# First feed-forward block: modulation weight pieces between w3 and w2 of a pair in the ring's list

### What does this kernel compute?

```python
mod = jax.nn.silu(c) @ ada_w[l] + ada_b[l]            # ada_w[l]: 1024 x 6144
sh_m, sc_m, g_m, sh_f, sc_f, g_f = jnp.split(mod, 6, axis=-1)
...
x = x + g_m[:, None, :] * y
hn = adaln(x, ffn_norm_g[l], sh_f, sc_f)
f = (jax.nn.silu(hn @ w1) * (hn @ w3)) @ w2           # w1, w3: 1024 x 2816, w2: 2816 x 1024
x = x + g_f[:, None, :] * f
```

### Which lines change?

Within each pair of the first feed-forward block the entries of the modulation weights move from ahead of w1 to between w3 and w2. The entries themselves, their number and their readers stay; each gets another number, and so another buffer of the ring. The last feed-forward block of the kernel uses the same function without modulation pieces, so its list is as it was.

```diff
--- before.py
+++ after.py
@@ -227,10 +227,10 @@
 
     def ffn(w1, w3, w2, o3, ff, beside=()):
         for c0 in range(0, ff, CW):
+            cols(w1, c0, CW)
+            cols(w3, o3 + c0, CW)
             for args in share(beside, c0 // CW, BESIDE) if c0 // CW < BESIDE else ():
                 ada(*args)
-            cols(w1, c0, CW)
-            cols(w3, o3 + c0, CW)
             st.add((0, CT, D, w2.rearrange("(k p) n -> p k n", p=P)[:, c0 // P:c0 // P + CT, :]))
 
     for i in range(KT):
```

### What does the profiler show before the change?

One profiled execution on the slowest core, in us unless ns is written; L12 is line 12 of the kernel. 1 busy time (PEld: TensorE's weight loads), 2 busy tenths in 40 slices (PEclk: granted clock), 3 DMA queues, 4 the chain that ended last, 5 costly groups with the idle time before them and its releaser, 6 DMA issues. The chain is left out here.

```text
span 2208.3 us, 38183 instructions
## 1 busy us (share of the span) xinstructions
PE 2048.2 (93%) x16548; PEld 1437.5 (65%) x16549; DVE 690.7 (31%) x1260; ACT 463.2 (21%) x930; POOL 0.2 (0%) x4
## 2 busy tenths in 40 slices
PE   7999999999988989999988889987998999799998
PEld 4787878877876664455623236632566886588887
DVE  2684324326632020121122121121214654621112
ACT  1333000023332111121122211121213215620001
POOL 0000000000000000000000000000000000000000
PEclk8999999999998999999999999999999999999999
DMA  9664576736336978879989999989994491033450
GB/s 374 223 229 153 203 290 231 269 122 222 118 131 255 380 288 286 300 269 372 358 353 405 410 405 377 378 326 405 387 390 151 153 312 51 16 118 134 153 172 20
DMA packets 222190, 562.24 MB, mean 255 GB/s; under 512 B 12856, under 2 KB 112072, under 8 KB 212296
## 3 DMA queue, kind: packets, MB, share of 16 engines
q1 hardware_dynamic: 217184, 552.35, 68.1%
q10 hardware_dynamic: 4840, 7.35, 1.0%
HBM read 558.60 MB, written 1.06 MB: 253 GB/s over the span
## 5 line engine op out<-in xcount | busy, mean ns | idle before, releaser
L1734 PE MATMUL ps<-ring,experts_xg 128*32 128x256 f32 (+1 forms) x6144 | 303.3, 353 | 24.6 <-issue 15.2
L1348 PE MATMUL ps<-hT,ring 128*128 128x256 f32 x1408 | 315.1, 383 | 9.7 <-DMA ring<-in_ffn_w 9.1
L1348 PEld LDWEIGHTS ps<-hT,ring 128*128 128x128 f32 x1408 | 268.6, 192 | 53.4 <-DMA ring<-in_ffn_w 12.9
L1734 PEld LDWEIGHTS ps<-ring,experts_xg 128*32 128x32 f32 x6144 | 196.9, 110 | 125.6 <-issue 28.7
L2042 DVE TENSOR_TENSOR experts_h<-experts_h,experts_u 128x1024 f32<-128x1024 f32 (+1 forms) x64 | 67.0, 1088 | 594.5 <-ACT experts_h L1975 594.5
L1726 PE MATMUL ps<-ring,experts_xg 128*64 128x512 f32 (+1 forms) x768 | 157.3, 546 | 34.4 <-DMA ring<-in_moe_w 26.7
L1361 PE MATMUL ps<-ffn_h,ring 128*128 128x256 f32 x704 | 159.0, 379 | 0.0
L1361 PEld LDWEIGHTS ps<-ffn_h,ring 128*128 128x128 f32 x704 | 133.7, 190 | 18.1
L655 PE MATMUL ps<-hT,ring 128*128 128x256 f32 (+1 forms) x704 | 141.0, 387 | 3.2 <-PEq L354 2.9
L1726 PEld LDWEIGHTS ps<-ring,experts_xg 128*64 128x64 f32 x768 | 52.1, 136 | 135.5 <-issue 84.8
L1793 PE MATMUL ps<-ring,experts_hT 128*32 128x256 f32 x2304 | 132.0, 379 | 1.4 <-issue 1.2
(11 more groups left out here) (437 smaller groups left out, 2198.2 us busy)
## 6 DMA issues: line engine op xcount, KB each, us to landing
ring<-in_moe_w SPq DMA_DIRECT2D x336, 1024.0 KB, 7.6
ring<-in_ada_w SPq DMA_DIRECT2D x48, 1024.0 KB, 7.4
ring<-in_w_in SPq DMA_DIRECT2D x33, 1024.0 KB, 7.2
ring<-in_ffn_w SPq DMA_DIRECT2D x33, 1024.0 KB, 10.3
ring<-in_w_ada SPq DMA_DIRECT2D x24, 1024.0 KB, 7.0
ring<-in_w_up SPq DMA_DIRECT2D x22, 1024.0 KB, 5.0
ring<-in_w_out SPq DMA_DIRECT2D x12, 1024.0 KB, 6.9
ring<-in_w_down SPq DMA_DIRECT2D x11, 1024.0 KB, 4.8
```

Source lines behind the costliest of these rows:

```text
L1348: mm = pe.matmul(up(i, j), w[:, k, (i % CT) * P:(i % CT + 1) * P], K.hT[:, k, :], start=(k == 0), stop=(k == KT - 1))
L1734: mm = pe.matmul(K.ps[32 * j:32 * j + 32, 4 + a // 512, a % 512:a % 512 + cw], xg[:, k, 32 * t:32 * t + 32], w[:, kk, cw * c:cw * (c + 1)] ...
```

### What were the times without the change?

| | |
|---|---|
| time, median of 3 runs | 2211.09 us (2209.76 to 2217.57) |
| the profiled execution's own time | 2210.13 us |
| its span in the profile | 2208.3 us |
| granted TensorE clock, mean | 0.983 |
| TensorE matmul busy | 2048.2 us (93%) |
| VectorE busy | 690.7 us (31%) |
| ScalarE busy | 463.2 us (21%) |
| bytes moved by DMA | 562.24 MB, 255 GB/s in the mean |
| the first feed-forward block | about 220 to 470 us |

### Faster or slower?

Faster: a run takes 0.66% less time than it did.

| | before | after |
|---|---|---|
| time, median of 6 runs each | 2214.96 us (2209.76 to 2219.56) | 2198.36 us (2196.39 to 2202.43) |
| ratio after / before | | 0.9934, 95% interval 0.992 to 0.9949 |
| the profiled execution's own time | 2210.13 us | 2198.16 us |
| span in the profile | 2208.3 us | 2196.4 us |
| TensorE matmul busy | 2048.2 us | 2044.8 us |

A forecast was written before the change was run, and what follows sets the result against it. The prediction took TensorE to bound the first feed-forward block, waiting only for w1. Waits of 9.1 us, clock 1.5 + 1.8 us and 0.1 us per short wait, together 12.8, off 2211.1 gave 2198.3 us; predicted 2199, 8 in 10 between 2194 and 2207.

The forecast's parts named there:

- That nothing but w1 held TensorE up, and that this would go: First feed-forward block: TensorE waits for no engine, only for w1, 9.1 us over six pairs; all six waits go.
- That w1 would be issued about ten microseconds ahead of its pair: First feed-forward block: at the head of the burst, w1 gets the slot freed about ten microseconds before the pair starts.
- That w2 would land in time although it now stands last: First feed-forward block: w2, behind at most 4 MB, lands about 10 us into the pair; first reader about 18 us in.
- That VectorE had room for later pieces: First feed-forward block: pieces reach VectorE 10 us later; one with two accumulators takes 4.7 us; no new wait comes.
- The feared way to a slower kernel: First feed-forward block: w2 or late pieces delay h, costing 2 us more than waits give back in nine pairs; about 2216 us.
- the waits: First feed-forward block: TensorE's six waits for w1 ahead of a pair's first matmul, 9.1 us together, all to go.
- The sum: First feed-forward block: 9.1 us of waiting, 1.5 + 1.8 us of lower clock, 0.1 us more per short wait; together 12.8 us.
- The clock's part: Behind the block's two long waits: 32 matmuls took 8.58 and 8.86 us against 7.07 us; 1.5 + 1.8 us go.
- The time forecast, 2199 us: Whole kernel: 2211.1 less 12.8 us is 2198.3 us, predicted as 2199 us; faster by over 0.5% had chance 0.60.
- That everything behind would move up unchanged: Behind the first feed-forward block: bytes and matmuls stay, and everything moves up by the 12.8 us gained.

### Why was the prediction right, and by how much its terms were off?

**The cause.** The kernel became faster (2214.96 to 2198.36 us, ratio 0.9934, interval 0.992 to 0.9949) because in the first feed-forward block w1 no longer travels behind up to 3 MB of modulation pieces. In the third pair w1 landed 11.5 us after its issue with three pieces ahead of it, and 5.3 us after with none. TensorE waited 9.1 us in six pairs for w1 before, and not at all after. The block (from its first matmul to the end of its last down product) went from 249.85 to 236.24 us. It is shown from both sides. With the list in its old order but only an eighth of each piece's bytes loaded, w1 was issued at the same moment and landed 5.7 us after it in the third pair, all waits were gone and the block took 236.23 us. With the pieces between w1 and w3, w3 was the late one and the block took 257.27 us. Some 3 of the 9.1 us were longer than the place behind the pieces alone makes them: the last of the sixteen parts of w1 straggled behind the others, by 1.6 us in the sixth pair and by 0.2 to 1.0 us in three more (an estimate from the trace's marks of completion). A w1 that lands 4.9 us ahead of its reader, as in the third pair after the change, hides that too.

**That nothing but w1 held TensorE up, and that this would go**: right. After the change TensorE was busy for all 236.24 us of the block, at a granted clock of 1.00.

**That w1 would be issued about ten microseconds ahead of its pair**: right. In the third pair it went out at 249.44 us and the pair started at 259.61 us. The median landing time of a feed-forward weight fell from 10.6 to 6.5 us.

**That w2 would land in time although it now stands last**: right for this kernel; no matmul waited for it. In the third pair it was forecast to land about 10 us into the pair and to be read about 18 us in. It was issued at 258.11 us, landed at 270.4, 10.8 us into the pair, and was first read at 276.87, 17.3 us in.

**That VectorE had room for later pieces**: right, and it was the claim with the least behind it. The forecast had the pieces 10 us later; in the third pair each landed 7.7 us later, reckoned from the block's start. VectorE did wait up to 5.0 us for a piece, but h came behind ScalarE's gate as before. How much room there was, the experiment with the pieces behind w2 shows: VectorE then stood still for up to 17 us, TensorE waited 12.0 us for h in six pairs, and the kernel was slower than before by 0.5% (interval 0.33 to 0.67%). The feared way to a slower kernel, late pieces that hold back h, was real one place further down the list. Its price was worked out loosely in the prediction: 2 us more than the waits give back, in each of nine pairs, is 18 us on top of 2211, or about 2229 us. The 2216 us given there are 18 us on top of 2198, with waits and dips both given back.

**The sum**, 9.1 us of waits, 3.3 us of lower clock behind the two long ones and 0.4 us behind the four short ones, together 12.8 us: measured in the block 13.6 us, inside the interval of the timed difference (11 to 18 us). The term that was too small is the waits. Laid start against start of the same matmuls in both traces, the six waits had pushed TensorE back by 10.0 us, the slow matmuls behind the two long ones by 3.3 us and those behind the four short ones by 0.3 us; the column of idle time counts from the modelled end of the last matmul and so leaves out a little of each wait. The clock's part was argued from two rows and then shown: with two and three matmuls put into the long waits and w1 as late as before, the 32 matmuls behind took 7.17 us instead of 8.58 and 8.86 us.

**The time forecast, 2199 us**, against 2198.36 measured: met so closely in part by luck. The sum was taken off 2211.09 us, the median of three executions. Six executions of the same kernel gave 2214.96 us, and ten others 2213.55. The start was some 2 to 4 us too low and the gain, about 15 us by the ratio, some 2 us larger than forecast, and the two misses cancel. The 13.6 us of the block are all of it that the traces show; the rest lies within the spread of the executions.

**The clock itself.** In the kernel before, the granted clock over the matmuls behind the two long waits was 0.82 and 0.80 of 2.4 GHz, the mean of a part at 1.2 GHz and the rest at 2.4; behind the waits up to 1.73 us it didn't fall. Not every long wait brings it: with the pieces between w1 and w3 the matmuls behind a wait of 3.05 us ran at 1.00. The Trainium skill, "TensorE: Matmul & The Clock Gate", section "HAM oscillation — how this bites in real kernels", describes waits for DMA that send the array back to its slow clock; the trace agrees in kind, with 1.5 and 1.8 us more for 32 matmuls behind idle stretches of 2.58 and 3.23 us.

**That everything behind would move up unchanged**: right; from the block's end to the kernel's the trace has 1738.47 us before and 1738.62 us after.

### What carries over to other kernels?

In a weight ring that is filled in list order, look at each entry's time between issue and need, not at the mean bandwidth (here 232 GB/s in the block before, far from the 400 that bursts reached). Count the megabytes ahead of it in the queue: here each cost 2 to 3 us of landing time. An entry that the busiest engine needs next should open a burst and not close it; entries for an engine with slack can go last, but only as far back as that engine's own deadline allows, since one place further cost 21 us here. And a wait of 2 to 4 us on TensorE can cost 1.4 to 1.8 us more than it shows, through the clock behind it.

### What did the runs show of the hardware?

- The loads of one burst landed one behind the other, in the order of their issue. Before the third pair of the kernel before, three pieces and w1 were issued within 1.4 us, at 247.87, 248.26, 248.73 and 249.21, and took 4.9, 7.0, 9.0 and 11.5 us to land; a 1 MB load of this block with nothing ahead of it took 4.7 to 6.6 us. The fourth landed 3.0 us behind the third, and with more in the queue most loads of this block landed 2.5 to 3.0 us behind the one ahead. A load in this block never landed ahead of one issued before it, in any of the seven traces. The Trainium skill, "DMA: Bandwidth & Descriptors", section "Queues, rings and completion order", says that each engine takes descriptors in ring order but that a later one may finish its write sooner. The first agrees with these landings; of the second no run here shows a case.
- One straggling part holds back a whole load. In the kernel with the pieces between w1 and w3, fifteen of the sixteen parts of the second pair's w3 had landed at 243.4 us, and the last came at 245.0; w2 behind it had fifteen at 245.9 and the last at 247.5. In the kernel before, the sixth pair's w1 had fifteen at 329.3 and the last at 330.9, which is half of its wait of 3.23 us. Of the w1 issued at 249.21 all sixteen came within 0.6 us. What delays a part was not measured.
- The clock doesn't fall behind every wait of a length. With the pieces between w1 and w3, waits of 2.18, 3.09 and 4.34 us were followed by 16 matmuls at 5.17 to 5.41 us, but one of 3.05 us by 16 at 3.72 us, the granted clock 1.00. The rows of granted clock of that kernel, over those four groups of 16:

```profile
245.02:250.27 5.25, 5.25 (x17) 4.29 (x17) 0.00 (x0) 0.00 (x0) 0.00 (x0) 0.67 0.03 13
270.75:274.30 3.55, 3.55 (x16) 3.14 (x17) 0.00 (x0) 0.00 (x0) 0.00 (x0) 1.00 0.50 198
341.28:346.29 5.01, 5.01 (x17) 4.21 (x17) 0.00 (x0) 0.00 (x0) 0.00 (x0) 0.70 0.10 39
411.13:416.38 5.25, 5.25 (x17) 4.29 (x18) 0.00 (x0) 0.00 (x0) 0.00 (x0) 0.67 0.32 128
```

- A float32 matmul of 128x512 whose result nobody reads held TensorE for 0.86 us, and the profile shows two records for each.
